# Last stage of a routed-expert layer: sums a tile further ahead, last tile by halves, first turning moved, gather offsets read in place

**Trace summary.** One profiled execution on the slowest core, in us unless ns is written; L12 is line 12 of the kernel. 1 busy time (PEld: TensorE's weight loads), 2 busy tenths in 40 slices (PEclk: granted clock), 3 DMA queues, 4 the chain that ended last, 5 costly groups with the idle time before them and its releaser, 6 DMA issues. The chain is left out here.

```text
span 1295.5 us, 19694 instructions
## 1 busy us (share of the span) xinstructions
PE 1212.7 (94%) x7464; PEld 953.4 (74%) x7464; DVE 609.7 (47%) x1093; ACT 505.7 (39%) x1072; POOL 118.2 (9%) x198
## 2 busy tenths in 40 slices
PE   6999999999989989978888999799999999999997
PEld 4878888888656656655556888569999999966776
DVE  4734674310344555588777334563343333334443
ACT  5722232221355555567565334432222222223221
POOL 2000000000000000000007100031111111103110
PEclk9999999999999999999899999789999999999999
DMA  8623444414276566452348982287877888744431
GB/s 294 208 65 102 145 133 129 136 49 157 99 242 207 190 201 183 139 208 68 112 158 236 258 290 105 81 305 265 283 251 258 268 274 271 223 154 144 166 111 49
DMA packets 101835, 233.65 MB, mean 180 GB/s; under 512 B 23174, under 2 KB 50833, under 8 KB 95612
## 3 DMA queue, kind: packets, MB, share of 16 engines
q1 hardware_dynamic: 79068, 166.50, 38.3%
q0 software_dynamic: 16160, 53.50, 14.0%
q10 hardware_dynamic: 6528, 12.58, 3.8%
HBM read 174.70 MB, written 59.81 MB: 181 GB/s over the span
## 5 line engine op out<-in xcount | busy, mean ns | idle before, releaser
L1853 PE MATMUL moe_gu<-moe_xT,moe_room 128*128 128x208 f32 x1024 | 188.2, 343 | 0.6 <-ACT moe_xT L1977 0.6
L438 PE MATMUL zp<-w_low,x_high 128*128 128x512 f32 x432 | 175.0, 405 | 11.3 <-DVE w_low L586 9.4
L1853 PEld LDWEIGHTS moe_gu<-moe_xT,moe_room 128*128 128x128 f32 x1024 | 182.0, 192 | 2.5 <-ACT moe_xT L1977 0.9
L438 PE MATMUL zp<-w_high,x_high 128*128 128x512 f32 x432 | 171.4, 397 | 0.0
L438 PE MATMUL zp<-w_high,x_low 128*128 128x512 f32 x432 | 171.3, 397 | 0.0
L521 ACT ACTIVATE z<-zp,ssx 128x512 f32<-128x512 f32 x54 | 37.2, 690 | 203.5 <-PE zp L438 203.5
L1033 PE MATMUL heads_turn<-ident,heads_prob 128*128 128x128 f32 x596 | 88.5, 281 | 24.0 <-ACT heads_probT L1109 23.0
L438 PEld LDWEIGHTS zp<-w_low,x_high 128*128 128x128 f32 x432 | 81.7, 189 | 31.8 <-DVE x_low L581 11.1
L1109 ACT ACTIVATE heads_probT<-heads_turn 128x512 f32<-128x512 f32 (+1 forms) x131 | 69.8, 549 | 79.2 <-PE heads_turn L1033 79.0
L438 PEld LDWEIGHTS zp<-w_high,x_high 128*128 128x128 f32 x432 | 81.6, 189 | 19.7
L438 PEld LDWEIGHTS zp<-w_high,x_low 128*128 128x128 f32 x432 | 81.7, 189 | 17.7
(11 more groups left out here) (350 smaller groups left out, 2126.0 us busy)
## 6 DMA issues: line engine op xcount, KB each, us to landing
moe_room<-in_w_gu SPq DMA_DIRECT2D x16, 2048.0 KB
moe_room<-in_w_ed POOLq DMA_DIRECT2D x16, 1024.0 KB, 11.4
scratch_grouped<-z POOLq DMA_DIRECT2D x32, 416.0 KB, 26.2
scratch_grouped<-moe_y SPq DMA_DIRECT2D x15, 832.0 KB
h<-in_w_in ACTq DMA_DIRECT2D x24, 512.0 KB, 4.8
scratch_qkT<-ring SPq DMA_DIRECT2D x36, 256.0 KB, 2.6
heads_ckT<-in_cache_kT SPq DMA_DIRECT2D x9, 1024.0 KB, 5.0
heads_cv<-in_cache_v SPq DMA_DIRECT2D x9, 1024.0 KB, 4.9
```

The costliest lines, as they stand in the source:

```text
L438: mm = pe.matmul(zp[:, U % 3, :], xs[:, k, n * P:n * P + P], ws[g % 2][:, k, :], start=(k == 0 and i == 0), stop=(k == KD - 1 and i == 2))
L1853: mm = pe.matmul(gu[:, u, side, BS * f:BS * f + BS], wgu[u][:, k, DE * side + P * f:DE * side + P * f + P], xT[u][:, k, :], start=(k == 0 ...
```

**Starting point.**

| | us |
|---|---|
| median of 3 runs | 1294.54 (1294.35 to 1295.92) |
| the profiled execution, its own time | 1297.28 |
| its span in the trace | 1295.5 |
| TensorE busy in the span | 1212.7 (94%) |
| VectorE busy | 609.7 (47%) |
| ScalarE busy | 505.7 (39%) |
| GpSimd busy | 118.2 (9%) |

**Computes.**

```python
def finish_layer(h, outs, p_i, ...):
    ...
    h = h + merged @ w_out
    y = hier_moe(rms_norm(h, norm_ffn).reshape(b * t, D_MODEL), ...)      # top 2 of 16 experts, SwiGLU
    h = h + y.reshape(b, t, D_MODEL).astype(h.dtype)
    gate = jax.nn.sigmoid((rms_norm(h, norm_ple) @ w_ple_gate).astype(jnp.float32))
    return h + ((p_i @ w_ple).astype(jnp.float32) * gate).astype(h.dtype)
```

**Patch.** Four edits in the expert and last stages:

- VectorE's order becomes `add(0)`, `lower(0)`, `add(1)`, and then for each n `lower(n+1)`, `add(n+2)`, `finish(n)`; GpSimd's gathers are issued one tile earlier, and the first load of a late embedding comes behind the first store.
- The last tile's sigmoid, product, sum and store are done in two halves of 512 columns, the first of them once the first half product is there.
- The turning of tile 0 stands between the two half products of the embedding of tile 4 instead of behind them; ScalarE's copies follow that order.
- For blocks 0, 1 and 2 the indirect DMA reads its offsets from the table itself; before, two columns of the table were first copied to `index`, for every block.

```diff
 # SyncE
-                load_late(EARLY_PLE)
-                for n in range(NT):
+                for n in range(NT - 1):
                     sp.wait_ge(finished, n + 1)
                     sp.dma_start(a["y"][n * P:n * P + P, :], yo[:, n % 2, :]).then_inc(out_stored[n % 2], 16)
+                    if n == 0:
+                        load_late(EARLY_PLE)
                     if EARLY_PLE < n + 6 < NT:
                         load_late(n + 6)
+                for half in two:
+                    sp.wait_ge(finished, NT + half)
+                    sp.dma_start(a["y"][(NT - 1) * P:NT * P, 512 * half:512 * half + 512],
+                                 yo[:, (NT - 1) % 2, 512 * half:512 * half + 512]).then_inc(out_stored[(NT - 1) % 2], 16)
...
 # GpSimd
-                    pool.tensor_copy(index[:, u, :], table[:, ds(2 * b, 2)]).then_inc(indexed, 1)
-                    wait(pool, indexed, b + 1, pool_turns)
+                    if isinstance(b, int):
+                        rows_of = lambda t: table[:, 2 * b + t:2 * b + t + 1]
+                    else:
+                        pool.tensor_copy(index[:, u, :], table[:, ds(2 * b, 2)]).then_inc(indexed, 1)
+                        wait(pool, indexed, b - 2, pool_turns)
+                        rows_of = lambda t: index[:, u, t:t + 1]
                     for t in two:
                         pool.indirect_dma_start(out=(xg_second if second else xg)[:, t, :], out_offset=None, in_=dram["x_rows"],
-                                                in_offset=bass.IndirectOffsetOnAxis(ap=index[:, u, t:t + 1], axis=0))\
+                                                in_offset=bass.IndirectOffsetOnAxis(ap=rows_of(t), axis=0))\
...
                 gather_rows(0)
+                gather_rows(1)
                 for n in range(NT):
-                    if n + 1 < NT:
-                        gather_rows(n + 1)
+                    if n + 2 < NT:
+                        gather_rows(n + 2)
                     scale(n)
...
 # TensorE (ple(n) takes the halves to do; gate(8, 0) also signals last_half)
-                for n in range(EARLY_PLE):
+                for n in range(EARLY_PLE - 1):
                     ple(n)
+                ple(EARLY_PLE - 1, (0,))
+                turn_rows(0)
+                ple(EARLY_PLE - 1, (1,))
                 pe.wait_ge(split_low, 2 * KD)
-                turn_rows(0)
...
 # ScalarE
+                def open_last():
+                    n = NT - 1
+                    act.wait_ge(scaled, n + 1)
+                    wait(act, finished, n - 1)
+                    for half in two:
+                        act.wait_ge(gated if half else last_half, n + 1 if half else 1)
+                        act.activation(gate_e[n % 2][:, 512 * half:512 * half + 512], gu[:, n % 2, half, :], ACT.Sigmoid,
+                                       scale=rstd[:, n:n + 1]).then_inc(gate_opened, 1)
...
-                for n in range(EARLY_PLE):
+                for n in range(EARLY_PLE - 1):
                     copy_ple(n)
+                copy_ple(EARLY_PLE - 1, (0,))
                 copy_rows(0)
+                copy_ple(EARLY_PLE - 1, (1,))
                 square(0)
                 for n in range(NT):
                     if n + 1 < NT:
                         copy_rows(n + 1)
                         square(n + 1)
-                    open_gate(n)
+                        open_gate(n)
+                open_last()
...
 # VectorE
+                def finish_last():
+                    n = NT - 1
+                    u = n % 2
+                    s = Steps(dve, finish_chain, n)
+                    dve.wait_ge(late_loaded[n - EARLY_PLE], 16)
+                    wait(dve, out_stored[u], 16 * (n // 2))
+                    for half in two:
+                        some = slice(512 * half, 512 * half + 512)
+                        dve.wait_ge(gate_opened, n + half + 1)
+                        s.then(dve.tensor_tensor(yo[:, u, some], pq[:, n % 6, some], gate_e[u][:, some], ALU.mult))
+                        dve.tensor_tensor(yo[:, u, some], yo[:, u, some], h[:, n, some], ALU.add).then_inc(finished, 1)
...
                 add_first()
                 lower(0)
-                for n in range(NT):
-                    if n + 1 < NT:
-                        add(n + 1)
-                        lower(n + 1)
+                add(1)
+                for n in range(NT - 1):
+                    lower(n + 1)
+                    if n + 2 < NT:
+                        add(n + 2)
                     finish(n)
+                finish_last()
```

More of the change, by code:

```diff
@@ L1705, in moe @@
         gated = sem("gated")
+        last_half = sem("last_half")
         gate_opened = sem("gate_opened")
@@ L1769, in load_late @@
                       .then_inc(late_loaded[n - EARLY_PLE], 16)
-                load_late(EARLY_PLE)
-                for n in range(NT):
+                for n in range(NT - 1):
                     sp.wait_ge(finished, n + 1)
                     sp.dma_start(a["y"][n * P:n * P + P, :], yo[:, n % 2, :]).then_inc(out_stored[n % 2], 16)
+                    if n == 0:
+                        load_late(EARLY_PLE)
                     if EARLY_PLE < n + 6 < NT:
                         load_late(n + 6)
+                for half in two:
+                    sp.wait_ge(finished, NT + half)
+                    sp.dma_start(a["y"][(NT - 1) * P:NT * P, 512 * half:512 * half + 512],
+                                 yo[:, (NT - 1) % 2, 512 * half:512 * half + 512]).then_inc(out_stored[(NT - 1) % 2], 16)
                 for u in two:
-                    sp.wait_ge(out_stored[u], 16 * ((NT + 1 - u) // 2))
+                    sp.wait_ge(out_stored[u], 16 * ((NT + 1 - u) // 2 + (u == (NT - 1) % 2)))
             @block.gpsimd
@@ L1897, in late, with ple @@
                     mm.then_inc(late_pled, 1)
-                def ple(n):
+                def ple(n, halves=two):
                     pe.wait_ge(p_loaded, 16)
-                    for half in two:
+                    for half in halves:
                         if n == 0 and half == 1:
@@ L1931, in gate @@
                         mm.then_inc(gated, 1)
+                    elif n == NT - 1:
+                        mm.then_inc(last_half, 1)
                 pe.wait_ge(chosen, 1)
@@ L1995, in step, with copy_ple @@
                         act.activation(wd_high[u], wd[u], ACT.Copy).then_inc(down_split, 1)
-                def copy_ple(n):
-                    for half in two:
+                def copy_ple(n, halves=two):
+                    for half in halves:
                         act.wait_ge(pled_half, 2 * n + half + 1)
```

**Estimate beforehand.** The prediction took TensorE to bound the last stage but for short gaps. Its terms, 5.3 + 1.5 + 1.7 + 0.5 = 9.0 us, took 1294.5 to 1285.5 us, range 1283.5 to 1288.0, faster by over 0.2% with 0.95.

**After the run.** Change in run time: -0.84%.

The changed kernel took 1286.77 us, the median of five runs (1281.62 to 1287.60), against 1295.92 for five runs of the kernel before. The ratio is 0.9916, with a 95% interval of 0.9889 to 0.9944: 0.6 to 1.1% faster. Two of the five runs, 1281.62 and 1282.73 us, were shorter than the other three (1286.77 to 1287.60); their mean granted clock was 0.991 and 0.990 against 0.984 to 0.985. The profiled execution took 1286.77 us; its span (first to last instruction) is 1285.2 us, against 1295.5 before.

What follows compares the result with a forecast made beforehand.

Steps and rivals of the forecast that it cites:

- last tile by halves: Behind the last matmul: halves leave about half of 3.58 us of sigmoid, product and sum, 1.7 us saved; store stays.
- the first turning: Ahead of the first gate product: half an embedding product fills TensorE's 1.6 us wait for tile 0's split, 1.5 us saved.
- the offsets read in place: Expert stage's first gather: dropping the 0.61 us copy and 0.30 us pause saves up to 0.9 us, taken as 0.5.
- The seven waits: Last stage: TensorE's seven stalls ahead of turnings close when VectorE adds a tile earlier, 5.3 us, all on the chain.
- The gathers would be in time: Last stage: gathers must be early too; issued a tile sooner, into buffers free a tile sooner, they bring no new wait.
- The prediction's strongest rival: Last stage: late gathers stall VectorE's additions, the seven gaps return and as many come with finishes, about 1296 us; no separate chance.
- the low end of the range: Whole kernel, 1283.5 us: the gather gains its full 0.9 us and the store is shorter.

**Why the kernel became faster, and where the prediction was right and wrong.**

The kernel became faster mainly by VectorE's new order. Before, TensorE stood still ahead of seven turnings (its transposes of a tile of `h`) in the last stage, because VectorE did a tile's final product and sum first and only then the additions that the next turning needs. With the additions ahead, the last stage's products took 107.14 us from first to last instead of 113.98. That edit alone in the kernel before gave 107.17 us; the old order put back in the changed kernel gave 113.97 us. It is 6.8 of the 10.3 us by which the span fell. The other parts are the last tile by halves (2.1 us) and the first turning (1.6 us); the offsets read in place gave nothing that reached the end. No run took out the halves or the first turning alone, but they act on different stretches of the chain, and each stretch is measured by itself.

**The seven waits: the mechanism was right, the term was too small.** The prediction priced the seven stalls of TensorE at 5.3 us, the sum of the waits that the profile lists, and the edit gave 6.84. One stall in the kernel before, the last matmuls, the turning and the first matmul behind it (start, us, instruction, wait):

```profile
1204.90 0.62 PE L1928 MATMUL moe_gu<-moe_wg_high,moe_wd_high 128*128 128x512 f32 x2
...
1206.29 1.09 PE L1918 MATMUL moe_tp<-ident,h 128*128 128x128 f32 x8 [0.76 <-DVE h L2107]
...
1207.13 0.48 PE L1928 MATMUL moe_gu<-w_low,moe_wd_high 128*128 128x512 f32 x1
```

The same place after:

```profile
1202.52 0.62 PE L1939 MATMUL moe_gu<-moe_wg_high,moe_wd_high 128*128 128x512 f32 x2
...
1202.98 1.03 PE L1929 MATMUL moe_tp<-ident,h 128*128 128x128 f32 x8
...
1203.77 0.48 PE L1939 MATMUL moe_gu<-w_low,moe_wd_high 128*128 128x512 f32 x1
```

The listed 0.76 us runs from the end of the last matmul's record (1205.52), an end that the profile models. Without a stall the turning starts 0.46 us after the start of that pair, 0.16 us before its record ends; with it, 1.39 us after. That is 0.93 us, and the gate's product follows the turning 0.05 us later too (0.84 against 0.79 us). So a stall costs 0.98 us from start to start, and seven make 6.9. The Trainium skill (TensorE: Matmul & The Clock Gate, "Step-by-step: what each phase is for") says that in a stream one matmul's drain overlaps the next one's fill; the records of this trace, which overlap by 0.16 us without a stall, agree.

**The gathers would be in time: right, but they need not have moved.** The prediction held that GpSimd's gathers of the expert rows had to be issued earlier too. With the new order and the gathers at their old place one addition waited 1.7 us for its rows, TensorE not at all, and the last stage again took 107.14 us. The prediction's strongest rival, that late gathers stall VectorE's additions and undo the gain, did not come true even then.

**The first turning between two half products: right.** Forecast 1.5 us, measured 1.63: from the first product of the embedding to the first gate product 18.04 us instead of 19.67. TensorE used to wait 1.6 us for the split of the first tile in a high and a low part. The half product of the embedding that now stands behind the turning (1.72 us) covers this split, and the wait is gone. With VectorE's order changed alone it was still there.

**The last tile by halves: right in kind, 0.4 us too small.** The prediction expected half as much work behind the last matmul: forecast 1.7 us, measured 2.09. Sigmoid, product and sum behind the last matmul went from 1.12, 1.24 and 1.22 us to 0.70, 0.70 and 0.69. From the end of the last matmul to the end of the sum that is 1288.76 to 1292.47 before and 1280.55 to 1282.71 after: 3.71 us became 2.16, 1.55 less. So the compute part was put 0.15 us too high. The rest, 0.54 us, is the store, which the sum had left unchanged (the low end of the range allowed for a shorter one): from the sum's end to the end of the span 3.03 us for 1024 columns, 2.49 us for 512.

**The offsets read in place: wrong.** The prediction gave it 0.5 us, up to 0.9, by adding up the copy (0.61 us) and the pause behind it (0.30 us). Of that only 0.12 us came: the first indirect DMA began 1.11 us after the table was ready with the copy and 0.99 us without, and in the changed kernel with the copies put back 1.12 us. The step that failed is that the DMA would start at once in the copy's place: without the copy its start came late by itself.

A product of VectorE on 128x480 elements ran in this gap. These are the kernel before and the changed kernel (start, us, instruction):

```profile
847.82 0.66 DVE L2209 TENSOR_TENSOR moe_xT<-block_counts,moe_before 128x480 f32<-128x480 f32 x1
```

```profile
848.01 0.66 DVE L2248 TENSOR_TENSOR moe_xT<-block_counts,moe_before 128x480 f32<-128x480 f32 x1
```

In the three traces with the copy, the copy ended 0.03 to 0.05 us after this product; in the three without, the DMA began 0.22 to 0.23 us after it. So the likely reason is that GpSimd's first instruction was held until VectorE's product ended, whichever instruction it was. No run moved that product, so this is not shown.

The 0.12 us did not reach the end. In the changed trace the table itself came 0.19 us later, ahead of the edit, and the rows took 7.27 us to land instead of 6.72; the first product of the embedding came 0.26 us later than before. From the table to the landed rows the traces with the copy took 9.0 to 9.2 us, those without 8.8 to 9.7, so no gain shows there either.

The forecast gain was 9.0 us; the medians differ by 9.2, the spans by 10.3. The spans show how the terms missed: one was too large by 0.5 us, and 0.26 us were lost ahead, against three that were too small by 1.5, 0.4 and 0.1 us. That the medians came within 0.2 us of the sum is luck in part, as the interval of the ratio allows 7.3 to 14.4 us. The time itself, forecast at 1285.5 us, was 1286.77; the forecast started from 1294.54 us for the kernel before, whose five runs have a median of 1295.92.

**What to carry to other kernels.**

A stall can cost more than the wait that the profile lists ahead of a matmul (0.98 against 0.76 us here). Measure the period of the loop (12.95 against 11.97 us here) and set it against the period that unstalled work would have, rather than adding up the listed waits. On an engine whose instructions run in the order of the program, as VectorE's do in these traces, put what the bottleneck engine waits for ahead of what only a store waits for. Before removing a short instruction from a chain, ask whether the instruction behind it would start at once in its place; here it did not.

**What the runs showed of the hardware.**

- **GpSimd stood still until a chain of VectorE's instructions ended.** Early in the expert stage VectorE runs 16 instructions back to back, each of 128x512 elements with two inputs in SBUF (the memory on the chip that the engines work from). GpSimd's next instruction, for the gather of block 2, is a copy before the change and an indirect DMA after it. It began in the midst of them and took 3.49 and 3.73 us, where a copy of the same shape took 0.23 us and the DMA behind it 0.97 us. The kernel before:

```profile
857.73 5.38 DVE L2057 SCALAR_TENSOR_TENSOR w_low<-w_gate_raw,norm_ple_cols,moe_wg_high 128x512 fp32r<-128x512 f32 x8
```

```profile
859.66 3.49 POOL L1788 COPY moe_index<-moe_table 104x2 uint32<-104x2 uint32 x1 [4.85 <-PE moe_tp L1847]
```

  The changed kernel:

```profile
858.27 5.38 DVE L2084 SCALAR_TENSOR_TENSOR w_low<-w_gate_raw,norm_ple_cols,moe_wg_high 128x512 fp32r<-128x512 f32 x8
```

```profile
860.80 3.73 POOL L1801 DMA_INDIRECT moe_room<-scratch_x_rows,moe_table  x1 [6.19 <-PE moe_tp L1858]
```

  In all six traces the copy ended 0.04 to 0.05 us, or the DMA 0.88 us, after VectorE's chain did, though the time from its own start to that end ranged from 2.8 to 4.4 us. The DMA engines were fully busy there too (share 1.03 and 1.04 from 859 to 867 us), but the ends go with VectorE's. Not every instruction is held: in the three traces with the copy an indirect DMA began about 0.56 us into the same chain and took 1.03 us. No run moved the chain, so what holds GpSimd is inferred from these times.
- **VectorE's additions slow GpSimd down.** In the last stage GpSimd raises one column to a power for each tile. In the changed kernel this took 1.61 us where it ran beside VectorE's sum, and 0.55 us for the last tile, where no addition ran:

```profile
1206.77 1.28 DVE L2134 SCALAR_TENSOR_TENSOR h<-moe_room,gates,h 128x1024 f32<-128x1024 f32 x1
```

```profile
1206.86 1.61 POOL L1835 TENSOR_TENSOR moe_rstd<-moe_rstd,root_counts 128x1 f32<-128x1 f32 x1
...
1265.96 0.55 POOL L1835 TENSOR_TENSOR moe_rstd<-moe_rstd,root_counts 128x1 f32<-128x1 f32 x1
```

  With the old order of VectorE put back the median of the nine was 0.56 us, and with the new order alone 1.61. It was off the path. The Trainium skill (GPSIMD Engine Reference, "1. Specifications") has the two engines share SBUF interfaces, with contention when VectorE's instruction has two inputs in SBUF; the addition is of that kind, and the trace agrees.
- **The clock in one short stretch differs from run to run.** The first 16 matmuls of the expert blocks took 5.67, 5.05 and 5.91 us in three traces (the kernel before, the changed kernel, the new order alone) and 3.08 us in the three others, with a mean granted clock from 859 to 867 us of 0.59, 0.62 and 0.62; in the other three it was 1.00 through these matmuls. From the routing table to the end of the expert blocks that is 307.4 against about 304.2 us, 3.2 us, a third of what the whole change is worth. The Trainium skill (TensorE: Matmul & The Clock Gate, "What's actually happening") calls the number of slow matmuls at a kernel's start variable from run to run of one kernel. These traces fit that, though each is of another kernel and the stretch is not at its start.
